# Attention on eight cores: the last four probability blocks of each turn added by GpSimd, with TensorE's sums eight steps later

### Which function is being tuned?

```python
def attend(q_blk):
    s = jnp.einsum('bqhd,bkhd->bhqk', q_blk, k).astype(jnp.float32) * scale
    p = jax.nn.softmax(s, axis=-1).astype(v.dtype)
    return jnp.einsum('bhqk,bkhd->bqhd', p, v)
```

### Which lines change?

TensorE's four bf16 matmuls per half are gone, and its f32 matmul over `accF` closes the sum alone. GpSimd, after each fold and as the exponentials of the four side tiles land, adds the four side buffers to `accF` in place, one after another. The sums now wait for the fourth of these additions and stand at step 74 of TensorE's program instead of step 66; the inverse and the normalisation move with them. `p_side` is a semaphore of an earlier stage used again from the count it has there.

```diff
-    SUM_AT = {64 * b + 66: b for b in range(2 * H - 1)}
+    SUM_AT = {64 * b + 74: b for b in range(2 * H - 1)}
     BL = 2 * H - 1
+    p_side, SIDE_AT = a_xn, sum(2 if i % 4 >= 2 or i >= 16 else 1 for i in range(18))
     PX = [wkv.rearrange("p k n -> p (k n)")[:, i * 1024:(i + 1) * 1024] for i in range(4)]
...
             if half == 0:
                 e.wait_ge(p_fold, b + 1)
                 if b < BL:
-                    e.wait_ge(p_exp, 64 * (b + 1))
+                    e.wait_ge(p_side, SIDE_AT + 4 * (b + 1))
             o = half * 512
-            inst = e.matmul(PB[bank], lhsT=onesf, rhs=accF[:, o:o + 512], start=True, stop=b == BL, skip_group_check=True)
-            if b < BL:
-                for i in range(4):
-                    inst = e.matmul(PB[bank], lhsT=ones, rhs=PX[i][:, o:o + 512], start=False, stop=i == 3, skip_group_check=True)
+            inst = e.matmul(PB[bank], lhsT=onesf, rhs=accF[:, o:o + 512], start=True, stop=True)
...
         wload(wCb, wC_d[:, 0:2048], 8, d_wC)
+        for b in range(BL):
+            e.wait_ge(p_fold, b + 1)
+            for i in range(4):
+                e.wait_ge(p_exp, 64 * b + 61 + i)
+                if i > 0:
+                    e.wait_ge(p_side, SIDE_AT + 4 * b + i)
+                tt(accF, PX[i], accF, ALU.add).then_inc(p_side, 1)
         e.wait_ge(p_sum, BL)
```

### What did one profiled run look like?

One profiled execution on the slowest core, in us unless ns is written; L12 is line 12 of the kernel. 1 busy time (PEld: TensorE's weight loads), 2 busy tenths in 40 slices (PEclk: granted clock), 3 DMA queues, 4 the chain that ended last, 5 costly groups with the idle time before them and its releaser, 6 DMA issues.

```text
span 2584.7 us, 56372 instructions; the slowest of 8 cores (2569.0 to 2584.7 us)
## 1 busy us (share of the span) xinstructions
PE 2451.2 (95%) x17899; PEld 1141.6 (44%) x17899; DVE 1919.8 (74%) x2187; ACT 1641.0 (63%) x1738; POOL 548.5 (21%) x462
## 2 busy tenths in 40 slices
PE   4888877799999999999999999999999999999999
PEld 1333332454444444444444444444555544444444
DVE  4677657699999999999999999966221277735971
ACT  3555557399999999999999999943111124412440
POOL 3455545300000000000000000013433224422440
PEclk8999999799999999999999999999999999999999
DMA  8888870452112030302112030040454226864754
GB/s 173 204 209 218 200 207 16 95 103 63 39 38 63 14 87 2 87 14 63 39 38 63 14 87 2 14 90 1 86 66 49 60 53 74 108 103 78 91 72 113
DMA packets 236871, 206.44 MB, mean 80 GB/s; under 512 B 110128, under 2 KB 191408, under 8 KB 236336
## 3 DMA queue, kind: packets, MB, share of 16 engines
q0 software_dynamic: 92368, 70.04, 20.1%
q1 hardware_dynamic: 144224, 132.80, 18.8%
HBM read 217.77 MB, written 46.66 MB: 102 GB/s over the span
## 4 chain that ended last, share of the span: by engine, by line
PE 80%; DVE 5%; DMA 4%; issue 3%; SPq 3%; ACT 2%; POOL 2%; DVEq 0%; ACTq 0%; POOLq 0%
PE psum L335 29%; PE psum L878 8%; PE psum L899 8%; PE psum L882 8%; PE psum L880 8%; PE psum L908 8%; PE psum L1140 6%; DVE big L1436 3%; DMA kT_keep<-big 2%; ACT big L1150 2%; POOL big L1885 1%; PE psum L917 1%; DMA v_keep<-big 1%; PE psum L920 1%; DMA big<-posp 1%
## 5 line engine op out<-in xcount | busy, mean ns | idle before, releaser
L1150 ACT ACTIVATE big<-psum,big 128x1024 bf16<-128x1024 f32 (+3 forms) x1134 | 1199.2, 1113 | 284.6 <-PE psum L335 237.7
L335 PE MATMUL psum<-big 128*128 128x512 bf16 (+4 forms) x5775 | 1091.0, 346 | 104.9 <-DVE big L1523 28.9
L1445 DVE TENSOR_TENSOR big<-big 128x1024 f32<-128x1024 bf16 (+4 forms) x994 | 1120.4, 1209 | 29.8 <-ACT big L1150 23.9
L335 PEld LDWEIGHTS psum<-big 128*128 128x128 bf16 x5775 | 507.7, 98 | 672.7 <-issue 191.0
L1150 ACT ACTIVATE big<-psum 128x1024 bf16<-128x1024 f32 (+4 forms) x371 | 279.4, 781 | 459.8 <-PE psum L335 422.0
L1436 DVE SCALAR_TENSOR_TENSOR big<-psum,big 128x1023 f32<-128x1023 f32 (+5 forms) x435 | 356.0, 843 | 58.9 <-ACT big L1150 30.9
L878 PE MATMUL psum<-big 64*128 64x512 bf16 x1024 | 385.5, 376 | 1.1 <-DMA big<-kT_keep 0.6
L879 PE MATMUL psum<-big 64*128 64x512 bf16 x1024 | 385.7, 377 | 0.0
L881 PE MATMUL psum<-big 64*128 64x512 bf16 x1024 | 385.5, 376 | 0.0
L883 PE MATMUL psum<-big 64*128 64x512 bf16 x1024 | 385.5, 376 | 0.0
L882 PE MATMUL psum<-big 64*128 64x512 bf16 x1024 | 385.5, 376 | 0.0
(11 more groups left out here) (92 smaller groups left out, 1825.9 us busy)
## 6 DMA issues: line engine op xcount, KB each, us to landing
big<-wup POOLq DMA_DIRECT2D x44, 512.0 KB, 6.1
big<-xkv POOLq DMA_DIRECT2D x16, 1024.0 KB, 14.7
kT_keep<-big SPq DMA_DIRECT2D x64, 256.0 KB, 6.8
v_keep<-big SPq DMA_DIRECT2D x64, 256.0 KB, 7.6
big<-kT_keep SPq DMA_DIRECT2D x64, 256.0 KB, 3.2
big<-kT_keep SPq DMA_DIRECT2D x128, 128.0 KB, 3.8
big<-v_keep SPq DMA_DIRECT2D x64, 256.0 KB, 4.1
big<-wdn POOLq DMA_DIRECT2D x16, 704.0 KB, 9.3
```

Of the source, the lines that this page charges most:

```text
L335: inst = e.matmul(out, lhsT=l, rhs=rh, start=(i == 0), stop=(i == len(pairs) - 1))
L1150: return e.activation(out=out, in_=in_, func=func, **kw)
L1445: return e.tensor_tensor(out=out, in0=in0, in1=in1, op=op)
```

### What were the times without the change?

| what | before |
| --- | --- |
| median of 3 runs | 2585.45 us (2584.86 to 2586.14) |
| profiled execution | 2586.21 us; span of the slowest core 2584.7 us |
| TensorE busy | 2451.2 us (95% of the span) |
| VectorE busy | 1919.8 us (74%) |
| ScalarE busy | 1641.0 us (63%) |
| GpSimd busy | 548.5 us (21%) |
| 900 to 1200 us, busy of 300 us | TensorE 299.97, VectorE 287.94, ScalarE 286.77, GpSimd 0.00 |
| granted TensorE clock, 900 to 1200 us | 1.00 of full speed |
| VectorE's copy from PSUM, one per block (L1697) | 9.7 us for 14 |

### Faster or slower?

The edit cost 2.8% of the run time.

The changed kernel takes 2658.87 us (median of 4 runs, 2655.78 to 2660.43) against 2585.68 us: +73 us, a ratio of 1.0278 with a 95% interval of 1.0251 to 1.0306. I call this distance the sweep from here on. Over the eight cores the sweep grew by 70 us in the mean and the span by 73. Of the 15 turns from one block to the next, 14 fall into the sweep (the first block has no turn before it, and the last turn comes behind the last cast), so a turn cost about 5.0 us.

The account below looks back on a forecast made before the run. The prediction took TensorE to set the time before the change, at 73.0 us a block, and VectorE, held up by GpSimd, after it. A loss of 4.6 us a turn at 15 turns gave +70 us: 2655 us, range 2580 to 2692.

Parts of the forecast that it names:

- The size of the blocking: VectorE's loss at each turn while GpSimd adds from SBUF: 4 x 2.35 - 0.7 = 8.7 us if held up fully.
- the heavier case: In the attention sweep, each GpSimd addition holds VectorE up for its length: block 79.1 us, +92 us over 15 turns.
- half the blocking: In the attention sweep, VectorE loses 4.4 us a turn to GpSimd's additions: block 74.8 us, +27 us.
- The 4.6 us a turn: The loss per turn taken for the forecast, leaning to full blocking of VectorE: +70 us over 15 turns.
- The removed matmuls: TensorE's four probability matmuls per half at each turn: 1.72 us a turn, 25.8 us at 15 turns, all on the path.
- the eight steps' delay: Sums placed later in TensorE's program: 8.6 us more for GpSimd's additions, which take some 10 us with hand-overs.
- the other side: GpSimd and VectorE hardly hinder each other, VectorE stays under TensorE's 71.3 us block: about 2565 us; faster by over 0.2%: 0.13.
- The sums' wait for GpSimd: At some turns TensorE's sums would wait about a microsecond for GpSimd's additions, even undisturbed.
- The ring: The probability buffers in the attention sweep, only six deep: a late VectorE soon stops ScalarE and TensorE; no separate size given.

### Why was the prediction right, and where its steps were off?

**The main cause.** The forecast was slower by about 70 us (2655 us, range 2580 to 2692), because GpSimd's additions would block VectorE's; measured was +73 us. The same four GpSimd additions a turn, put on the kernel before into a scratch that nobody waits for, with TensorE's work unchanged and its clock at full speed, stretched the attention sweep from 1098.6 to 1162.5 us, by 64 us, and the kernel by 71 to 74 us where every core had a clock of 0.98 or more (2654.3 us against 2580.2 to 2583.6). Replaced by memsets, which read nothing, they left the sweep at 1098.0 us. So what costs is that GpSimd's additions read SBUF beside VectorE's operations, most of which take two inputs from SBUF, in a sweep where VectorE has almost no room. The Trainium skill, "SBUF — State Buffer", section "Who interferes with whom", says that a VectorE instruction with two SBUF inputs contends with a GpSimd instruction that reads SBUF, not with one that only writes it; the traces agree, with additions of 1216 ns beside memsets and up to 3161 ns beside GpSimd's additions.

**The size of the blocking: too high per turn.** The prediction charged VectorE 8.7 us a turn: four blockings of 2.35 us, less 0.7 on the copy from PSUM. The trace of the changed kernel shows, in the turn read, three blockings of about 1.94 us: a cast of 2.63 us for 0.69, and two additions of about 3.16 us for 1.22. That is 5.8 us. The busy times of 14 turns agree: 58 additions at 1.202 instead of 1.140 us are 3.6 us, and two casts 49.8/14 - 18.0/14 = 2.3 us more, 5.9 in all. The first GpSimd addition fell on the copy from PSUM and on time in which VectorE was idle. The source of the whole term, two operations of an earlier stage that took 2.96 instead of 1.50 us beside a GpSimd addition, was thus a good guide: it made a loss of each GpSimd addition's length likely, and the loss was most of it.

**VectorE's idle time: left out.** The sum made VectorE's busy time the length of the block, 79.1 us in the heavier case and 74.8 at half the blocking. In fact VectorE has 70.4 + 5.8 = 76.2 us of work, and a block with a turn takes 78.2 us on core 2. The rest, 2.0 us, is idle time: VectorE was busy 1021.74 of the 1050 us from 550 to 1600 us, with 14 turns in them, and most of the idle time is the wait at each turn for TensorE's last products before the copy from PSUM (21.1 us, 18.2 before). The two slips work against each other. The 4.6 us a turn that the prediction settled on lay between its two cases without a sum of its own; the sweeps show 5.0 in the mean. That 2655 us came so near to 2658.87 is partly luck.

**The removed matmuls and the later sums: the gain about right, its price left out.** The prediction put the matmuls at 1.72 us a turn, 25.8 us in all, on the path if nothing took TensorE's place, and counted the eight steps' delay only as time won for GpSimd. Neither entered the +70 us, which came from VectorE alone; they made the other side, "about 2565 us" should the engines hardly hinder each other. With GpSimd's additions left out altogether, at full clock, the sweep fell only from 1098.6 to 1087.7 us, and the kernel by 13 to 16 us (2567.3 and 2567.5 us against 2580.2 to 2583.6), which would take 2585.68 us to some 2569 to 2573, an estimate. The step that missed is the later place of the sums, put at nothing. With the sums moved eight steps and nothing else changed, TensorE waits 0.43 us at each turn for VectorE's copy and 0.24 us for ScalarE (6.0 and 3.4 us in 14 turns), where before it waited for neither: the sums had filled that time. Over 15 turns that is about 10 us, an estimate, and it accounts for most of what is missing; about 3 us of the sweep stay open. With the sums at the later step in both kernels, taking the matmuls out shortened the sweep by 19 to 20 us of the 24.1 us that its 14 turns held, on cores with a clock of 0.96 to 0.97.

With GpSimd's additions in, the removed matmuls and the later sums together gave nothing: the changed kernel's sweep, 1163 to 1171 us at a clock of 0.96 to 0.98, is no shorter than that of the old kernel with the same additions (1162.5 us, full clock). VectorE sets the block there.

**The sums' wait for GpSimd: named, and harmless.** The prediction saw the sums wait about a microsecond at some turns. In the turn read they did not: the fourth addition ended at 1057.64 us and the first sum began at 1062.3, since the late VectorE had put step 74 off as well. With the additions sent to a scratch and no wait at the sums, the sweep took 1167.5 to 1171.8 us on cores at 0.96 to 0.98 of the clock, against 1163 to 1171 us for the changed kernel: nothing gained.

**The ring.** The prediction said that with six buffers for the exponentials a late VectorE would soon stop ScalarE and TensorE, and it does. These are the waits of the changed kernel on core 2, 550 to 1650 us:

```profile
PE psum L879 <- ACT big L1148: 44.4, 42, 1.8
ACT big L1148 <- PE psum L884: 40.9, 21, 2.8
ACT big L1148 <- DVE big L1443: 38.6, 21, 2.0
```

ScalarE waits 38.6 us for buffers that VectorE has yet to read, TensorE 44.4 us for ScalarE.

**The clock: not foreseen.** Where TensorE pauses in the turn, its granted clock falls. Four stretches after GpSimd's additions in the changed kernel, core 2 (busy us of TensorE, weight loads, VectorE, ScalarE, GpSimd; granted clock, share of DMA, GB/s):

```profile
1054.00:1058.00 4.00, 3.06 (x30) 1.34 (x26) 4.00 (x2) 1.48 (x2) 3.49 (x2) 1.00 0.00 0
1058.00:1062.00 4.00, 2.19 (x14) 0.69 (x10) 4.00 (x4) 3.15 (x3) 0.00 (x0) 0.68 0.00 0
1062.00:1066.00 4.00, 4.00 (x11) 1.07 (x10) 4.00 (x5) 1.31 (x2) 0.00 (x0) 0.50 0.47 131
1066.00:1070.00 4.00, 4.00 (x30) 1.63 (x32) 4.00 (x4) 3.78 (x4) 0.00 (x0) 0.97 0.29 66
```

TensorE was busy 3.06 and 2.19 of 4 us, and then stood at 0.50, the lower of its two levels (1.2 of 2.4 GHz), through the third stretch; with the shares of low clock that 0.68 and 0.97 imply in the stretches beside it, that is nearly 7 us. The f32 matmul of the sums' first half, which the profile counts as two, fell into it and stands on the chain with 2.00 us; in the kernel before, at full clock, it has 1.05 us. The Trainium skill, "TensorE: Matmul & The Clock Gate", Part 1, puts it that "the default state is throttled, and activity releases the throttle"; the rows agree. VectorE was busy all of these 16 us, so little of this need show in the time. A bound: the changed kernel's core with the best clock in the stretch from 550 to 1600 us (0.98) had a sweep of 1162.7 us, that with the worst (0.96) 1170.7 us. That the clock made these 8 us follows only from their order; it was not isolated.

### What carries over to other kernels?

Work moved to GpSimd is not free for VectorE: where both read SBUF, VectorE lost about 1.94 us to each GpSimd addition of some 2.4 us that it met, so the price has to be set against VectorE's room in that stage, which was about 3 us in a 73 us block here. If GpSimd must work beside a tight VectorE, let its work write without reading (VectorE's two-input additions kept their length then, its casts did not), or place it under VectorE's copies from PSUM, which kept their 692 ns.

A small piece of work can be worth more in its place than it costs. The sums stood where TensorE would else have waited for the copy and for ScalarE; eight steps on they left 0.67 us of pauses at each turn, more than a third of the 1.72 us of matmuls that the change removed there. So before moving work of an engine that is busy all the time, ask what it would wait for without it.

### What did the runs show of the hardware that was not expected?

- When the two met, GpSimd was hardly held up in the turn shown: its four additions took 10.4 us in a row although VectorE ran back to back, while the VectorE operation beside each of the last three grew by 1.94 us.
- VectorE's cast from bf16 to f32 is slowed by writes as well: from 685 to 1239 ns beside memsets, where the two-input additions kept their length. The Trainium skill, "SBUF — State Buffer", section "Who interferes with whom", counts casts among the operations that can enter a mode with two ports, and says that such a mode contends with GpSimd; the run agrees.
- Less work for TensorE went with a lower clock: with GpSimd's additions into the scratch, the kernel with the eight matmuls and the sums at step 66 kept 1.00 of its clock on four cores and a sweep of 1162.5 us, with no wait of TensorE for ScalarE over 1.0 us; the one without them and with the sums at step 74 had 0.96 to 0.98 and 1167.5 to 1171.8 us, with waits of up to 1.8 us. The two ran on different chips and differ in the place of the sums, so this is an observation and not a proof.
